# Half of W_down loaded one slot earlier, into memory shared with the mixer's q, k, v, differences and P

## The chip, the cores and the metric

The kernel runs on one Trainium2 chip, as the same program on its 8 cores, each with its own data and with nothing exchanged between them. The time is that of the slowest core, in microseconds of device time. A core has an engine for matrix products (PE, with its weight loads PEld), a vector engine (DVE), a scalar engine (ACT), a general one (POOL) and one that here only issues transfers (SP). They run side by side and meet through semaphores: an instruction raises one when it is done, and another engine waits until it has reached a value. Transfers run on 16 DMA engines per core. They are issued from SP, or from POOL where they convert float32 to bfloat16 on the way or add to what is at their destination.

## The reference

One layer of a decoder with 4096 prompt tokens per core (and 16 learned tokens ahead of them), and 16 further sequences of one token each per core that have caches:

```python
h = rms_norm(x, g_pre_mix)
q, k, v, u = mixer_projection(h, w_in, b_in)          # 1024 -> 512 + 128 + 128 + 512
attn = window_attention_prompt(q, k, v, sinks, slopes)  # each token reads itself and 128 before it
pool = multiscale_pool(u, 0, w_pool, pool_scale)        # trailing means over 2/4/8/16, minus the token
mix = concatenate([rms_norm(attn, g_attn_out), rms_norm(pool, g_pool_out)]) @ w_o
x = x + rms_norm(mix, g_post_mix)
up = rms_norm(x, g_pre_ffn) @ w_up                      # 1024 -> 2 * 2816
x = x + rms_norm(conv_ffn(up, conv_w, conv_b, w_down), g_post_ffn)
# conv_ffn: causal depthwise convolution of width 3, gelu(gate) * value, @ w_down (2816 -> 1024)
```

## The kernel before

The program has two stages. The **mixer** works through 33 blocks of 128 rows, one per slot p = 0 to 32 (`NSLOT` is 33): scores, softmax, attention times v, the pooling product, `W_o`, the norm after it, and the sum with x. That sum is a transfer that POOL issues (`add_x`, L1615): it reads the block of x from memory and adds it to `z` in place. When it has landed, SP stores `z` as rows of `y_prompt` (`store`, L1878). There are two buffers `z`.

The **FFN** works through 8 windows of 510 rows. In a window there are 22 units j: unit j makes two up-projections of 128 channels (gate and value, 8 matmuls of 512 columns each), `tap_unit` on ACT and `conv_unit` or `conv` on DVE apply the convolution, `gelu_unit` on ACT and `mul_unit` on POOL make the product, which goes to `a_sb[:, j, :]`. Each gate and value pair has two PSUM banks, in a ring of three pairs, so unit k of the up-projections waits for the convolution of unit k - 3. Then `down` multiplies four tiles of up to 128 rows by `W_down`, 22 matmuls for each half of the columns. Each tile's result is squared, scaled, and added to `y_prompt` (`tail_sq`, `tail`, POOL's `store`).

The first window is begun inside the mixer: its units 0 to 7 lie in slots 29 to 32 (`early_units`). So the mixer's last slots hold the FFN's first weights already. `W_up` is cut into four groups of units, (0 to 5), (6 to 11), (12 to 16) and (17 to 21), and each group is loaded in 8 parts by POOL (`load_up_part(q, r)`, L1699). Groups 0 and 1 have memory of their own, group 2 takes the place of `W_in`, and group 3 that of the pooling mixer's sums (`up3_free` waits until these are done).

`W_down` is loaded in two halves of 11 units (`load_wdn`, L2370), by POOL, at j = 11 and j = 12 of the first window; the first waits until the mixer's last `z` is made. Each half is 2816 KB in bfloat16 at its destination. In the first window `down` is cut so that two tiles do their first 11 units ahead of the wait for the second half.

The order on every engine is written out by hand. The parts of it that the change and the prediction touch:

- POOL in a slot from 29 on: `add_x(p - 2)`, loads of weights, small powers and sums; in slot 32 five loads of group 3 lie between the products of the early units.
- SP after the mixer: `store(32)` waits for the last `z<-xp`; behind it come `load_norm(4)` and `load_norm(5)` (L2418, rows of `y_prompt` for the norms of the next window), `g_post_ffn`, and then `turn(n)` (L2426), a transfer that transposes a normed block into `x1nT`.
- ACT in the first window: at j = 16, after the taps of unit 16, `norm_sq(4)` (L2114) waits for the block that `load_norm(4)` brought. The taps of unit 17 are behind it. `norm_sq(5)` waits for the transpose of block 4.
- PE in the first window: the units, then `down`. The first `down` waits until 20 of the 22 products are made (`a_mul`). The up-projections of the second window wait for all four transposes (`d_nT` at 64).

Of the kernel before, what the change touches and what calls it, by code (L numbers as in the profile page):

```python
# [12 lines left out]
D = 1024  # L13
# [30 lines left out]
def build_program():  # L44
# [51 lines left out]
    with contextlib.ExitStack() as top:  # L96
# [43 lines left out]
        qT1 = U[:, 4224:5248].bitcast(BF16).rearrange("p (i n) -> p i n", i=4)  # L140
        t.z = ring(top, "z", [128, D], F32, 2)
        t.ytmp = t.z

        b0 = sb(top, "block0", [128, 1024], F32)
        t.g_pre_ffn_bc = b0
# [148 lines left out]
        with contextlib.ExitStack() as s1:  # L294
            t.W_o = sb(s1, "W_o", [128, 8, D], BF16)
            t.W_pool = sb(s1, "W_pool", [128, 4, 128], BF16)
            t.rows = sb(s1, "rows", [26, 128], F32)
            t.fm = sb(s1, "fm", [128, 26], F32)
            t.fmq = sb(s1, "fmq", [128, 4], F32)
            t.qsc = sb(s1, "qsc", [128, 4], F32)  # L300
            t.ones = sb(s1, "ones", [128, 1], F32)
            t.sink_bc = sb(s1, "sink_bc", [128, 8], F32)
            t.nsink = sb(s1, "nsink", [128, 8], F32)
            t.b_v = sb(s1, "b_v", [128, 128], F32)
            t.b_k = sb(s1, "b_k", [128, 128], F32)
            t.g_post_mix_bc = sb(s1, "g_post_mix_bc", [128, D], F32)
            t.B = sb(s1, "B", [128, 256], BF16)
            t.cinv = sb(s1, "cinv", [128, 4, 16], F32)
            t.ssq = ring(s1, "ssq", [128, 4], F32, 6)
            t.xT = [xT0, xT1]  # L310
            t.qT = [sb(s1, "qT0", [128, 4, 512], BF16), qT1]
            t.kT = ring(s1, "kT", [128, 640], BF16, 2)
            t.dd = ring(s1, "dd", [128, 4, 512], BF16, 2)
            t.v = ring(s1, "v", [128, 128], BF16, 12)
            dd1 = t.dd[1][:].rearrange("p g n -> p (g n)").bitcast(F32)
            t.kv_out = dd1[:, 512:768]
            t.nm = ring(s1, "nm", [128, 8], F32, 2)
            t.den = ring(s1, "den", [128, 8], F32, 2)
            t.sd = ring(s1, "sd", [128, 8], F32, 2)
            t.es = ring(s1, "es", [128, 8], F32, 2)  # L320
            t.rd = ring(s1, "rd", [128, 8], F32, 2)
            t.P = ring(s1, "P", [128, 4, 256], BF16, 2)
            t.PT = ring(s1, "PT", [128, 8, 128], BF16, 2)
            t.attn = ring(s1, "attn_sb", [128, 512], F32, 2)
            t.mix_in = ring(s1, "mix_in", [128, D], BF16, 2)
            t.mixT = sb(s1, "mixT", [128, 8, 128], BF16)
            t.sq_out = sb(s1, "sq_out", [128, D], BF16)

            t.k0m = sb(s1, "k0m", [128, 16], BF16)
            t.k0f = sb(s1, "k0f", [128, 16], F32)  # L330
            t.meta_rows = sb(s1, "meta_rows", [128, 1], F32)
            t.v0 = sb(s1, "v_b0", [128, 128], BF16)
            t.us0 = sb(s1, "us0", [128, 4, NS], F32)
            t.ws0 = sb(s1, "ws0", [128, 4, NS], F32)
            t.B0 = sb(s1, "B0", [128, 3, 32], F32)
            t.C0 = sb(s1, "C0", [128, 2, 32], F32)
            t.E0 = sb(s1, "E0", [128, 32], F32)
            t.d0 = sb(s1, "d0", [128, 16], F32)
            t.sbias = sb(s1, "sbias", [128, 129], F32)
            t.sink_hb = sb(s1, "sink_hb", [128, 1], F32)  # L340
            t.vn_hb = sb(s1, "vn_hb", [128, 64], F32)
            t.sm = sb(s1, "sm", [128, 8], F32)

            t.St = early[:, 0:128]
            t.PTs = early[:, 128:256]
            t.OT = early[:, 256:384]
            t.qk0 = early[:, 384:512]
            t.Sall = early[:, 512:641]
            t.Pm = early[:, 644:773]
            t.o_hb = early[:, 832:896]  # L350
            t.attn0 = early[:, 1280:1792]
            t.pp_sb = dd1[:, 0:512]

            t.x0T = t.PT[0]
            t.raw = early[:, 10240:10528].rearrange("p (i b) -> p i b", b=32)
            t.b_kvu = t.z[0][:, 0:768]
            t.z0 = t.z[1][:, 0:768]
            t.wp_in = t.attn[0]
            t.ps_bc = t.attn[1]
            t.cw_in = t.win[2][:, 0:512].rearrange("p (i c) -> p i c", i=4)  # L360
            st = Names()
            st.banks = Banks()
            st.ring = {}
            st.dve = 0
            st.pl = 0
            st.out = 0
            st.out_p = 0
            mix_pe(nc.tensor, t, s, st)
            mix_act(nc.scalar, d, t, s, st)
            mix_dve(nc.vector, t, s, st)  # L370
            mix_pool(nc.gpsimd, d, t, s, st)
            mix_sp(nc.sync, d, t, s, st)

        with contextlib.ExitStack() as s2:
            t.W_dn = sb(s2, "W_dn", [128, NJ, D], BF16)
            t.g_post_ffn_bc = sb(s2, "g_post_ffn_bc", [128, D], F32)
            t.xb2 = sb(s2, "xb2", [128, D], BF16)
            t.ssq2 = ring(s2, "ssq_f", [128, 4], F32, 8)
# [1236 lines left out]
        pool.dma_start(out=z[:], in_=d.xp[(B - 1) * 128:B * 128, :], accum_op=ALU.add).then_inc(s.d_zx[p % 2], 16)  # L1615


def mix_pool(pool, d, t, s, st):
    def step(ins):
        st.pl += 1  # L1620
# [158 lines left out]
    for p in range(NSLOT):  # L1779
# [29 lines left out]
        elif p < NSLOT - 1:  # L1809
            if p == LATE:  # L1810
                pool.wait_ge(s.v_mm, 32)
            if p == 31:
                store_rows()
            add_x(p - 2)
            if p == 29:
                for r in range(4):
                    load_up_part(2, r)
            if p == 31:
                up3_free()
                load_up_part(3, 0)  # L1820
                load_up_part(3, 1)
            sink_diff(p + 1)
            f_pow(p)
            mix_in_late(p)
            den_sum(p + 1)
            if p < NSLOT - 2:
                g_pow(p - 1)
            if p == 30:
                for r in range(4, 8):
                    load_up_part(2, r)  # L1830
            if p == 31:
                load_up_part(3, 2)
        else:
            mul_unit(pool, t, s, 4)
            g_pow(p - 2)
            mul_unit(pool, t, s, 5)
            f_pow(p)
            add_x(p - 2)
            load_up_part(3, 3)
            mul_unit(pool, t, s, 0)  # L1840
            mul_unit(pool, t, s, 1)
            g_pow(p - 1)
            mul_unit(pool, t, s, 2)
            add_x(p - 1)
            load_up_part(3, 4)
            load_up_part(3, 5)
            mul_unit(pool, t, s, 3)
            mul_unit(pool, t, s, 6)
            load_up_part(3, 6)
            load_up_part(3, 7)  # L1850


def mix_sp(sp, d, t, s, st):
# [154 lines left out]
def ffn_pe(pe, t, s, st):  # L2008
# [15 lines left out]
    def down(w, i, j0=0, j1=NJ, halves=(0, 1)):  # L2024
        n = 4 * w + i
        M = tail_rows(n)
        for half in halves:
            bk = tail_banks(n)[half]
            if j0 == 0:
                before = claim(bk, s.t_y, 2 * tail_turn(n) + half + 1)  # L2030
                pe.wait_ge(before[0], before[1])
            for j in range(j0, j1):
                if i == 0 and half == 0 and j >= NJ - 2:
                    pe.wait_ge(s.a_mul, w * NJ + j + 1)
                elif i == 0 and half == 0 and j == 0:
                    pe.wait_ge(s.a_mul, w * NJ + NJ - 2)
                ins = pe.matmul(out=bank(t, bk)[0:M, :], lhsT=t.a_sb[:, j, i * 128:i * 128 + M],  # L2037
                                rhs=t.W_dn[:, j, half * 512:(half + 1) * 512], start=(j == 0), stop=(j == NJ - 1))
            if j1 == NJ:
                ins.then_inc(s.dn_mm, 1)  # L2040

# [13 lines left out]
    def mini_down():  # L2055
# [2 lines left out]
        pe.wait_ge(before[0], before[1])  # L2058
        for c in range(8):
            for j in range(NJ):  # L2060
                ins = pe.matmul(out=bank(t, TR2[0])[:, c * 32:(c + 1) * 32], lhsT=t.W_dn[:, j, c * 128:(c + 1) * 128],
                                rhs=t.a_m[:, j, :], start=(j == 0), stop=(j == NJ - 1))
        ins.then_inc(s.ym_mm, 1)

# [10 lines left out]
    for w in range(NWIN):  # L2075
# [11 lines left out]
        if w == 0:  # L2087

            pe.wait_ge(s.d_wdn[0], 16)
            down(0, 0, 0, NJ // 2)  # L2090
            down(0, 1, 0, NJ // 2)
            pe.wait_ge(s.d_wdn[1], 16)
            down(0, 0, NJ // 2, NJ)
            down(0, 1, NJ // 2, NJ)
        for i in range(2 if w == 0 else 0, 4):
            if w == LAST and i == 3:
                mini_down()
            if w == LAST and i == 3:
# [239 lines left out]
def ffn_pool(pool, d, t, s, st):  # L2338
# [24 lines left out]
            r = WOUT * (n // 4) + 128 * (n % 4)  # L2363
            pool.dma_start(out=d.y_prompt[r:r + M, :], in_=y[0:M, :], accum_op=ALU.add).then_inc(s.d_y[n % 2], 16)

    def load_wdn(i):
        if i == 0:
            pool.wait_ge(s.z, 2 * NSLOT)
            pool.wait_ge(s.out_p, 48)
        pool.dma_start(out=t.W_dn[:, 11 * i:11 * i + 11, :],  # L2370
                       in_=d.w_down[1408 * i:1408 * i + 1408, :].rearrange("(j p) n -> p j n", p=128)).then_inc(s.d_wdn[i], 16)

    for w in range(NWIN):
        for j in range(NEARLY if w == 0 else 0, NJ + 1):
            if w == 0 and j == 9:
# [2 lines left out]
                mul_unit(pool, t, s, w * NJ + j - 1)  # L2378
            if w == 0 and j == 10:
                add_x_of(pool, d, t, s, NSLOT - 1)  # L2380
            if w == 0 and j in (11, 12):
                load_wdn(j - 11)
            if j == 4 and w > 0:
                tail_power(4 * w - 1)
            if j == 6 and w > 0:
# [166 lines left out]
```

## Time and profile before

| what | us |
|---|---|
| median of 3 runs | 1386.53 (1384.0 to 1386.95) |
| the profiled execution, its own time | 1385.48 |
| its span (slowest core, 2) | 1384.4 |
| spans of the 8 cores | 1380.4 to 1384.4 |
| mean granted clock of PE, of the cores | 0.991 to 0.994 |
| PE busy | 1315.5 (95%) |
| DVE busy | 935.5 (68%) |
| ACT busy | 791.7 (57%) |
| POOL busy | 544.1 (39%) |

The mixer takes roughly the first 460 us of the span, and the FFN's windows the rest. An engine that is busy for a large share is not waiting often; what counts for the end is where PE sits idle, since the chain of work that ended last runs over PE for 74% of the span. The profile's clock column gives the share of full speed that PE was granted: 1.00 is 2.4 GHz and 0.50 is 1.2 GHz.

Sizes of the transfers, from the profile's list of issues: `z<-xp` 512 KB, `y_prompt<-z` 512 KB, `x_in<-y_prompt` 512 KB, `g_post_ffn_bc` 512 KB, a part of `W_up` 384 or 320 KB, a half of `W_down` 2816 KB. All are counted at the destination, where a weight is bfloat16.

### The profile page before, as it was taken

The page shows a single profiled execution, that of the slowest core. Times are in us where ns is not written, and L with a number is a line of the kernel's source. Part 1 is how long each engine was busy: PE and PEld are TensorE (multiplying, and loading weights), DVE is VectorE, ACT ScalarE, POOL GpSimd, SP SyncE. Part 2 cuts the span into 40 slices and gives each one's busy share as a digit, 9 for nine tenths or more (in the row PEclk, how much of TensorE's full clock was granted, in tenths as well). Part 3 has the DMA queues.
Part 4 walks back from the last instruction along what each step waited for, and adds up shares of the span by engine and source line. Part 5 has one row for each costly group of instructions (what it writes and reads, how often), then busy time and mean ns, then how long its engine had stood idle before and what let it go on. Part 6 is the DMA issues. An engine that isn't in the chain of part 4 may idle for free.

```text
span 1384.4 us, 27297 instructions; the slowest of 8 cores (1380.4 to 1384.4 us)
## 1 busy us (share of the span) xinstructions
PE 1315.5 (95%) x8184; PEld 671.3 (48%) x8330; DVE 935.5 (68%) x2016; ACT 791.7 (57%) x1716; POOL 544.1 (39%) x636
## 2 busy tenths in 40 slices
PE   4799999999998997999999999999999999999998
PEld 2455665555554443444544544444454454444454
DVE  3688777888898772685388188368548728827872
ACT  4679788899887551464366166256336516615631
POOL 1544554765564641243144144134324314423321
PEclk9999999999999999999999999999999999999999
DMA  8845446778768697223511412312321231133005
GB/s 265 264 124 138 114 119 155 165 169 192 157 126 165 137 184 142 46 61 77 100 39 48 67 16 63 60 22 55 62 31 39 69 46 31 43 40 50 0 19 76
DMA packets 81028, 130.71 MB, mean 94 GB/s; under 512 B 43657, under 2 KB 53095, under 8 KB 80820
## 3 DMA queue, kind: packets, MB, share of 16 engines
q0 software_dynamic: 20992, 50.77, 24.5%
q1 hardware_dynamic: 59324, 78.04, 19.7%
q8 instruction: 71, 1.16, 0.3%
q14 instruction: 73, 0.60, 0.1%
q10 hardware_dynamic: 568, 0.14, 0.1%
HBM read 104.52 MB, written 37.33 MB: 102 GB/s over the span
## 4 chain that ended last, share of the span: by engine, by line
PE 74%; DVE 7%; issue 6%; DMA 4%; ACT 4%; POOL 4%; DVEq 0%; SPq 0%; ACTq 0%; POOLq 0%
PE ps L551 38%; PE ps L2037 19%; PE ps L673 5%; PE ps L767 4%; DMA W_dn<-w_down 3%; DVE ps L1268 1%; POOL act_out L597 1%; ACT P L1002 1%; PE ps L858 1%; PE ps L714 1%; PE ps L663 1%; DVE z L1203 1%; ACT act_out L562 1%; DVE act_out L580 1%; PE ps L756 1%
## 5 line engine op out<-in xcount | busy, mean ns | idle before, releaser
L2210 DVE SCALAR_TENSOR_TENSOR act_out<-ps,cwb,act_out 128x510 f32<-128x510 f32 x672 | 462.9, 743 | 136.3 <-ACT act_out L562 132.7
L562 ACT ACTIVATE act_out<-ps,cwb 128x510 f32<-128x510 f32 x352 | 272.2, 774 | 252.1 <-PE ps L551 201.6
L597 POOL TENSOR_TENSOR act_out<-act_out 128x510 bf16<-128x510 f32 x176 | 231.4, 1317 | 391.1 <-ACT act_out L569 390.0
L2037 PE MATMUL ps<-W_dn,act_out 128*128 128x512 bf16 (+1 forms) x1389 | 308.8, 382 | 11.1 <-DMA W_dn<-w_down 9.0
L2037 PEld LDWEIGHTS ps<-W_dn,act_out 128*128 128x128 bf16 (+1 forms) x1408 | 151.5, 108 | 166.6 <-issue 18.2
L551 PE MATMUL ps<-xT,W_up 128*128 128x512 bf16 x750 | 167.1, 379 | 2.2 <-DVE act_out L580 1.2
L551 PE MATMUL ps<-x1nT,W_up 128*128 128x512 bf16 x752 | 165.1, 379 | 1.0 <-issue 0.2
L1002 ACT ACTIVATE P<-ps,nm 128x256 bf16<-128x256 f32 (+2 forms) x264 | 119.7, 468 | 22.1 <-DVE nm L1268 21.8
L2132 ACT ACTIVATE z<-ps 128x512 f32<-128x512 f32 (+1 forms) x62 | 36.8, 594 | 163.1 <-PE ps L2037 147.8
L767 PE MATMUL ps<-W_o,mixT 128*128 128x512 bf16 x499 | 122.6, 379 | 5.6 <-DVE z L1203 3.7
L1268 DVE CUSTOM_DVE_ANT_0 ps<-ps,B,nsink 128x256 f32<-128x256 f32 (+2 forms) x264 | 112.1, 477 | 11.5 <-PE ps L706 10.9
L551 PEld LDWEIGHTS ps<-x1nT,W_up 128*128 128x128 bf16 x768 | 75.0, 98 | 90.3
L569 ACT ACTIVATE act_out<-act_out 128x510 f32<-128x510 f32 x176 | 109.1, 621 | 15.0 <-DVE act_out L2210 13.7
L551 PEld LDWEIGHTS ps<-xT,W_up 128*128 128x128 bf16 x768 | 74.3, 98 | 89.2 <-issue 2.2
L2222 DVE TENSOR_TENSOR ssq_f<-ssq_f 128x1 f32<-128x1 f32 (+1 forms) x32 | 5.0, 156 | 133.7 <-ACT z L2132 131.7
L1667 POOL TENSOR_TENSOR up_pool<-up_pool 128x527 f32<-128x527 f32 (+2 forms) x80 | 87.3, 1091 | 11.7 <-ACT up_pool L987 3.2
L767 PEld LDWEIGHTS ps<-W_o,mixT 128*128 128x128 bf16 x528 | 48.1, 98 | 58.9 <-issue 11.0
L2348 POOL TENSOR_TENSOR stat<-stat,mhalf 128x1 f32<-128x1 f32 (+2 forms) x33 | 18.3, 555 | 145.1 <-DVE stat L418 145.0
L1626 POOL TENSOR_TENSOR stat<-stat,mhalf 128x2 f32<-128x2 f32 (+1 forms) x70 | 50.3, 719 | 56.8 <-DVE stat L418 54.1
L551 PE MATMUL ps<-xT,W_in 128*128 128x512 bf16 x313 | 69.3, 379 | 0.4
L551 PE MATMUL ps<-x1nT,up_pool 128*128 128x512 bf16 x313 | 69.3, 379 | 0.4
L551 PE MATMUL ps<-xT,up_pool 128*128 128x512 bf16 x312 | 69.3, 379 | 0.4
(233 smaller groups left out, 1727.4 us busy)
## 6 DMA issues: line engine op xcount, KB each, us to landing
z<-xp POOLq DMA_DIRECT2D x32, 512.0 KB, 5.5
y_prompt<-z SPq DMA_DIRECT2D x32, 512.0 KB, 4.1
act_out<-xp SPq DMA_DIRECT2D x31, 512.0 KB, 5.0
x_in<-y_prompt SPq DMA_DIRECT2D x28, 512.0 KB, 3.9
y_prompt<-z POOLq DMA_DIRECT2D x24, 512.0 KB, 6.1
W_up<-w_up POOLq DMA_DIRECT2D x16, 384.0 KB, 6.2
W_dn<-w_down POOLq DMA_DIRECT2D x2, 2816.0 KB, 40.2
W_up<-w_in SPq DMA_DIRECT2D x8, 640.0 KB, 15.3
```

The lines of the kernel that those rows point to most:

```text
L551: ins = pe.matmul(out=bank(t, bk), lhsT=up_weights(t, hv, j, c), rhs=t.x1nT[(k // NJ) % 2][:, c, :], start=(c == 0), stop=(c == 7))
L562: act.activation(out=cc_of(t, k, hv)[:, 0:WOUT], in_=bank(t, up_bank(k, hv))[:, 2:512], func=AF.Identity, bias=t.cwb[:, ch, 3:4], scale=t. ...
L569: act.activation(out=c, in_=c, func=AF.Gelu_apprx_tanh).then_inc(s.gelu, 1)
L597: pool.tensor_tensor(out=t.a_sb[:, j, 0:WOUT], in0=cc_of(t, k, 0)[:, 0:WOUT], in1=cc_of(t, k, 1)[:, 0:WOUT], op=ALU.mult).then_inc(s.a_mul, 1)
L673: ins = pe.matmul(out=bank(t, bk), lhsT=t.W_in[:, c, c0:c0 + 128], rhs=t.xT[sn % 2][:, c, :], start=(c == 0), stop=(c == 7))
L767: ins = pe.matmul(out=bank(t, bk), lhsT=t.mixT[:, c, :], rhs=t.W_o[:, c, half * 512:(half + 1) * 512], start=(c == 0), stop=(c == 7))
L1002: act.activation(out=t.P[half][:, n, k0:256], in_=bank(t, QKB[j])[:, i * 256 + k0:(i + 1) * 256], func=AF.Exp, bias=t.nm[p % 2][:, h:h + 1 ...
L1268: ins = dve.tensor_tensor_reduce(out=bank(t, QKB[j])[:, i * 256 + k0:(i + 1) * 256], in0=bank(t, QKB[j])[:, i * 256 + k0:(i + 1) * 256], i ...
L1626: pool.tensor_tensor(out=out, in0=in_, in1=m, op=ALU.pow).then_inc(done, 1)
L1667: ins = pool.tensor_tensor(out=dst[:, lo:528], in0=src[:, lo:528], in1=src[:, lo - sh:528 - sh], op=ALU.add)
L2037: ins = pe.matmul(out=bank(t, bk)[0:M, :], lhsT=t.a_sb[:, j, i * 128:i * 128 + M], rhs=t.W_dn[:, j, half * 512:(half + 1) * 512], start=(j ...
L2210: dve.scalar_tensor_tensor(out=c, in0=bank(t, up_bank(k, hv))[:, i:i + WOUT], scalar=t.cwb[:, hv * NJ + j, i:i + 1], in1=c, op0=ALU.mult, ...
```

## The change

The tensors qT (first buffer), kT, dd, v and P of the mixer are moved into one block of memory, `down_mix`, of 11264 bfloat16 a partition. The same block holds the first half of `W_down`. The second half has its own memory among the FFN's tensors. `load_wdn(0)` is now issued in slot 32, behind `add_x(31)`, and waits for the last product with v, the last pooling product, and the stores that read from the block. `load_wdn(1)` is issued at j = 11.

The parts of `W_up` move: group 2's parts 4 to 7 from slot 30 to 29; group 3's parts 0 to 3 to slot 30, and parts 4 to 7 to slot 31. None is left in slot 32, where there had been five.

In the first window, three tiles do their first 11 units ahead of the wait for the second half of `W_down`, where it had been two.

```diff
@@ -140,6 +140,15 @@
         qT1 = U[:, 4224:5248].bitcast(BF16).rearrange("p (i n) -> p i n", i=4)
         t.z = ring(top, "z", [128, D], F32, 2)
         t.ytmp = t.z
+
+        M = sb(top, "down_mix", [128, 11264], BF16)
+        t.W_dn = [M[:].rearrange("p (j n) -> p j n", j=11)]
+        t.qT = [M[:, 0:2048].rearrange("p (i n) -> p i n", i=4), qT1]
+        t.kT = [M[:, 2048 + 640 * i:2688 + 640 * i] for i in range(2)]
+        t.dd = [M[:, 3328 + 2048 * i:5376 + 2048 * i].rearrange("p (g n) -> p g n", g=4) for i in range(2)]
+        dd1 = M[:, 5376:7424].bitcast(F32)
+        t.v = [M[:, 7424 + 128 * i:7552 + 128 * i] for i in range(12)]
+        t.P = [M[:, 8960 + 1024 * i:9984 + 1024 * i].rearrange("p (n k) -> p n k", n=4) for i in range(2)]
 
         b0 = sb(top, "block0", [128, 1024], F32)
         t.g_pre_ffn_bc = b0
@@ -308,18 +317,12 @@
             t.cinv = sb(s1, "cinv", [128, 4, 16], F32)
             t.ssq = ring(s1, "ssq", [128, 4], F32, 6)
             t.xT = [xT0, xT1]
-            t.qT = [sb(s1, "qT0", [128, 4, 512], BF16), qT1]
-            t.kT = ring(s1, "kT", [128, 640], BF16, 2)
-            t.dd = ring(s1, "dd", [128, 4, 512], BF16, 2)
-            t.v = ring(s1, "v", [128, 128], BF16, 12)
-            dd1 = t.dd[1][:].rearrange("p g n -> p (g n)").bitcast(F32)
             t.kv_out = dd1[:, 512:768]
             t.nm = ring(s1, "nm", [128, 8], F32, 2)
             t.den = ring(s1, "den", [128, 8], F32, 2)
             t.sd = ring(s1, "sd", [128, 8], F32, 2)
             t.es = ring(s1, "es", [128, 8], F32, 2)
             t.rd = ring(s1, "rd", [128, 8], F32, 2)
-            t.P = ring(s1, "P", [128, 4, 256], BF16, 2)
             t.PT = ring(s1, "PT", [128, 8, 128], BF16, 2)
             t.attn = ring(s1, "attn_sb", [128, 512], F32, 2)
             t.mix_in = ring(s1, "mix_in", [128, D], BF16, 2)
@@ -372,7 +375,7 @@
             mix_sp(nc.sync, d, t, s, st)
 
         with contextlib.ExitStack() as s2:
-            t.W_dn = sb(s2, "W_dn", [128, NJ, D], BF16)
+            t.W_dn.append(sb(s2, "W_dn1", [128, 11, D], BF16))
             t.g_post_ffn_bc = sb(s2, "g_post_ffn_bc", [128, D], F32)
             t.xb2 = sb(s2, "xb2", [128, D], BF16)
             t.ssq2 = ring(s2, "ssq_f", [128, 4], F32, 8)
@@ -1615,6 +1618,18 @@
         pool.dma_start(out=z[:], in_=d.xp[(B - 1) * 128:B * 128, :], accum_op=ALU.add).then_inc(s.d_zx[p % 2], 16)
 
 
+def load_wdn(pool, d, t, s, i):
+
+    if i == 0:
+        pool.wait_ge(s.pv, NSLOT)
+        pool.wait_ge(s.pool_mm, NSLOT)
+    else:
+        pool.wait_ge(s.z, 2 * NSLOT)
+    pool.wait_ge(s.out_p, 48)
+    pool.dma_start(out=t.W_dn[i][:],
+                   in_=d.w_down[1408 * i:1408 * i + 1408, :].rearrange("(j p) n -> p j n", p=128)).then_inc(s.d_wdn[i], 16)
+
+
 def mix_pool(pool, d, t, s, st):
     def step(ins):
         st.pl += 1
@@ -1816,38 +1831,38 @@
                 for r in range(4):
                     load_up_part(2, r)
             if p == 31:
-                up3_free()
-                load_up_part(3, 0)
-                load_up_part(3, 1)
+                load_up_part(3, 4)
+                load_up_part(3, 5)
             sink_diff(p + 1)
             f_pow(p)
             mix_in_late(p)
             den_sum(p + 1)
             if p < NSLOT - 2:
                 g_pow(p - 1)
-            if p == 30:
+            if p == 29:
                 for r in range(4, 8):
                     load_up_part(2, r)
+            if p == 30:
+                up3_free()
+                for r in range(4):
+                    load_up_part(3, r)
             if p == 31:
-                load_up_part(3, 2)
+                load_up_part(3, 6)
+                load_up_part(3, 7)
         else:
             mul_unit(pool, t, s, 4)
             g_pow(p - 2)
             mul_unit(pool, t, s, 5)
             f_pow(p)
             add_x(p - 2)
-            load_up_part(3, 3)
             mul_unit(pool, t, s, 0)
             mul_unit(pool, t, s, 1)
             g_pow(p - 1)
             mul_unit(pool, t, s, 2)
             add_x(p - 1)
-            load_up_part(3, 4)
-            load_up_part(3, 5)
+            load_wdn(pool, d, t, s, 0)
             mul_unit(pool, t, s, 3)
             mul_unit(pool, t, s, 6)
-            load_up_part(3, 6)
-            load_up_part(3, 7)
 
 
 def mix_sp(sp, d, t, s, st):
@@ -2035,7 +2050,7 @@
                 elif i == 0 and half == 0 and j == 0:
                     pe.wait_ge(s.a_mul, w * NJ + NJ - 2)
                 ins = pe.matmul(out=bank(t, bk)[0:M, :], lhsT=t.a_sb[:, j, i * 128:i * 128 + M],
-                                rhs=t.W_dn[:, j, half * 512:(half + 1) * 512], start=(j == 0), stop=(j == NJ - 1))
+                                rhs=t.W_dn[j // 11][:, j % 11, half * 512:(half + 1) * 512], start=(j == 0), stop=(j == NJ - 1))
             if j1 == NJ:
                 ins.then_inc(s.dn_mm, 1)
 
@@ -2058,7 +2073,7 @@
         pe.wait_ge(before[0], before[1])
         for c in range(8):
             for j in range(NJ):
-                ins = pe.matmul(out=bank(t, TR2[0])[:, c * 32:(c + 1) * 32], lhsT=t.W_dn[:, j, c * 128:(c + 1) * 128],
+                ins = pe.matmul(out=bank(t, TR2[0])[:, c * 32:(c + 1) * 32], lhsT=t.W_dn[j // 11][:, j % 11, c * 128:(c + 1) * 128],
                                 rhs=t.a_m[:, j, :], start=(j == 0), stop=(j == NJ - 1))
         ins.then_inc(s.ym_mm, 1)
 
@@ -2087,12 +2102,12 @@
         if w == 0:
 
             pe.wait_ge(s.d_wdn[0], 16)
-            down(0, 0, 0, NJ // 2)
-            down(0, 1, 0, NJ // 2)
+            for i in range(3):
+                down(0, i, 0, NJ // 2)
             pe.wait_ge(s.d_wdn[1], 16)
-            down(0, 0, NJ // 2, NJ)
-            down(0, 1, NJ // 2, NJ)
-        for i in range(2 if w == 0 else 0, 4):
+            for i in range(3):
+                down(0, i, NJ // 2, NJ)
+        for i in range(3 if w == 0 else 0, 4):
             if w == LAST and i == 3:
                 mini_down()
             if w == LAST and i == 3:
@@ -2363,13 +2378,6 @@
             r = WOUT * (n // 4) + 128 * (n % 4)
             pool.dma_start(out=d.y_prompt[r:r + M, :], in_=y[0:M, :], accum_op=ALU.add).then_inc(s.d_y[n % 2], 16)
 
-    def load_wdn(i):
-        if i == 0:
-            pool.wait_ge(s.z, 2 * NSLOT)
-            pool.wait_ge(s.out_p, 48)
-        pool.dma_start(out=t.W_dn[:, 11 * i:11 * i + 11, :],
-                       in_=d.w_down[1408 * i:1408 * i + 1408, :].rearrange("(j p) n -> p j n", p=128)).then_inc(s.d_wdn[i], 16)
-
     for w in range(NWIN):
         for j in range(NEARLY if w == 0 else 0, NJ + 1):
             if w == 0 and j == 9:
@@ -2378,8 +2386,8 @@
                 mul_unit(pool, t, s, w * NJ + j - 1)
             if w == 0 and j == 10:
                 add_x_of(pool, d, t, s, NSLOT - 1)
-            if w == 0 and j in (11, 12):
-                load_wdn(j - 11)
+            if w == 0 and j == 11:
+                load_wdn(pool, d, t, s, 1)
             if j == 4 and w > 0:
                 tail_power(4 * w - 1)
             if j == 6 and w > 0:
```

## Rows read from the trace of the kernel before

**Rows 1.** Timeline of PE, about the first `down`: start, us, engine, line, operation.

```profile
458.37 0.61 PE L756 MATMUL ps<-ident_b,mix_in 128*128 128x128 bf16 x8 [2.01 <-DVE mix_in L1313]
...
495.07 17.43 PE L551 MATMUL ps<-xT,up_pool 128*128 128x512 bf16 x78
514.51 11.34 PE L2037 MATMUL ps<-W_dn,act_out 128*128 128x512 bf16 x43 [2.01 <-DMA W_dn<-w_down]
...
532.83 30.24 PE L2037 MATMUL ps<-W_dn,act_out 128*128 128x512 bf16 x130 [6.97 <-DMA W_dn<-w_down]
```

**Rows 2.** The chain that ended last, the same stretch: start, us, what.

```profile
484.72 47.97 DMA W_dn<-w_down
```

**Rows 3.** Stretches: engines' busy time, then granted clock, DMA share, GB/s.

```profile
455.00:460.00 5.00, 2.99 (x21) 1.45 (x19) 4.89 (x5) 2.41 (x5) 2.99 (x4) 1.00 0.85 142
515.00:520.00 5.00, 5.00 (x17) 1.90 (x16) 2.04 (x3) 0.63 (x1) 1.95 (x2) 0.66 1.11 168
530.00:535.00 5.00, 2.17 (x6) 0.83 (x7) 1.44 (x2) 1.15 (x2) 0.55 (x1) 0.50 0.31 102
```

**Rows 4.** Timeline of POOL, slots 30 to 32 and the first window.

```profile
422.24 0.94 POOL L1615 DMA_DIRECT2D z<-xp  x1 [5.08 <-DVE z L1203]
...
431.47 2.95 POOL L1699 DMA_DIRECT2D W_in<-w_up  x4
...
443.38 0.78 POOL L1699 DMA_DIRECT2D up_pool<-w_up  x1
445.13 1.26 POOL L597 TENSOR_TENSOR act_out<-act_out 128x510 bf16<-128x510 f32 x1 [0.96 <-DVE act_out L580]
...
454.19 1.03 POOL L1699 DMA_DIRECT2D up_pool<-w_up  x1
...
462.85 0.94 POOL L1615 DMA_DIRECT2D z<-xp  x1 [1.33 <-DVE z L1203]
...
479.65 0.95 POOL L1615 DMA_DIRECT2D z<-xp  x1 [2.59 <-DVE z L1203]
...
481.54 1.43 POOL L2370 DMA_DIRECT2D W_dn<-w_down  x1
...
511.12 1.52 POOL L597 TENSOR_TENSOR act_out<-act_out 128x510 bf16<-128x510 f32 x1 [1.77 <-ACT act_out L569]
```

**Rows 5.** Issue to landing of the two halves of W_down (L2370).

```profile
DMA to landing us min/median/max: 32.5/40.2/48.0
```

**Rows 6.** Issue to landing of z<-xp (L1615): issued at 462.85, then at 479.65.

```profile
DMA to landing us min/median/max: 6.4/6.4/6.4
DMA to landing us min/median/max: 6.2/6.2/6.2
```

**Rows 7.** Issue to landing: four parts issued 431.47 to 434.42; z<-xp issued at 436.51.

```profile
DMA to landing us min/median/max: 5.6/8.6/10.2
DMA to landing us min/median/max: 10.3/10.3/10.3
```

**Rows 8.** Two stretches, columns as in rows 3, read for GB/s.

```profile
493.00:494.00 1.00, 1.00 (x7) 0.41 (x6) 1.00 (x2) 0.34 (x1) 0.44 (x1) 1.00 1.13 301
508.50:511.50 3.00, 3.00 (x16) 1.35 (x15) 3.00 (x6) 1.98 (x3) 1.23 (x2) 1.00 1.08 153
```

**Rows 9.** Timelines of SP, ACT and DVE about the norm of block 4.

```profile
486.43 0.94 SPq L2418 DMA_DIRECT2D x_in<-y_prompt  x2
...
499.51 1.06 ACT L2114 ACTIVATE xb<-x_in 128x1024 bf16<-128x1024 f32 x1 [3.40 <-DMA x_in<-y_prompt]
...
502.61 2.06 DVE L2210 SCALAR_TENSOR_TENSOR act_out<-ps,cwb,act_out 128x510 f32<-128x510 f32 x3 [0.43 <-ACT act_out L562]
```

**Rows 10.** ACT and SP: tile 0's second square, block 7's transpose and its landing.

```profile
539.42 0.60 ACT L2132 ACTIVATE z<-ps 128x512 f32<-128x512 f32 x1 [1.69 <-PE ps L2037]
...
554.19 1.24 SPq L2426 DMA_TRANSPOSE x1nT<-xb  x1
DMA to landing us min/median/max: 3.1/3.1/3.1
```

## The prediction

> **What bounds the kernel now.** I first read the shares by engine (PE is busy for 95%, and the chain of waits runs over PE for 74% of the span), then the chain in order of time, to see where it leaves PE for long. It does so once: from 484.72 it lies for 47.97 us on the transfer of the second half of `W_down` [rows 2]. Then PE's timeline there [rows 1]. PE ends the units of the first window at 495.07 + 17.43 = 512.50, waits 2.01 us for the first half, works 11.34 us on the first units of two tiles, waits 6.97 us for the second half, and works from 532.83 for 30.24 us. Its second window can start at about 562.9 (the end less 0.17, as the next matmul overlaps the tail of the last). Last the clock [rows 3]: 0.66 in 515 to 520 and 0.50 in 530 to 535, so after both pauses PE works for a while at 1.2 GHz. After a pause of the same 2.01 us at 458.37 [rows 1] it stays at 1.00 [rows 3].
>
> 80 matmuls from 495.07 take 17.43 us; without the 0.38 of the last one that is 0.216 a matmul. At it the two tiles' 44 matmuls would be 9.5 us and took 11.34 (1.8 lost), and the 132 after the second wait would be 28.5 and took 30.1 (1.6 lost). The loss is 2.0 + 7.0 + 1.8 + 1.6 = 12.4 us. The rest of the kernel behind it is PE working without such a gap, so what is gained here reaches the end.
>
> **W_down earlier: the gain.** The first `down` must wait for 20 products in any case, and the 20th is made at 511.12 + 1.52 = 512.64 [rows 4]. From there 176 matmuls (4 tiles of 44) at 0.216 are 38.0 us: 550.6, against 562.9. So 12.3 us is all that these loads can give. Half 0 is now issued behind `add_x(31)`, at 462.85 [rows 4] instead of 481.54, and half 1 at 481.54 instead of 484.72. Three first halves (66 matmuls, 14.2 us) stand ahead of the wait for half 1, so that PE asks for it at 512.64 + 14.2 = 526.9 or later.
>
> **What the early load is in the way of.** POOL's transfers land in the order of their issue. The `z<-xp` of 436.51 was issued behind four parts of W_up and took 10.3 us, that is to 446.8, 2.9 us behind the last part (at most 433.7 + 10.2 = 443.9) [rows 4, 7]; with nothing ahead one takes 6.2 to 6.4 [rows 6]. The halves of `W_down` land 18.7 us apart (481.54 + 32.5 = 514.0 and 484.7 + 48.0 = 532.7) [rows 2, 4, 5]. After the change, the last block's `z<-xp`, issued at 479.65, stands behind half 0. This one is waited for: SP stores that z first, and only then issues `x_in<-y_prompt` for block 4 (486.43), which ACT waits for at 499.51, 3.40 us already [rows 9]. ACT has the taps of unit 17 and all later ones behind that wait.
>
> When does half 0 land? `z<-xp` of slot 31 lands at 462.85 + 6.4 = 469.25, or 0.7 sooner (below): 468.6. Alone on the engines a half moves at 153 GB/s (508.5 to 511.5) [rows 8]: 2816 KB are 2.88 MB, so 18.8 us. SP's store of that z falls into it: 0.52 MB at 301 GB/s, the rate of a stretch full of such copies [rows 8], is 1.7 us. Then the last `z<-xp` at 2.9. Sum: 468.6 + 18.8 + 1.7 + 2.9 = 492.0, against 479.65 + 6.2 = 485.85. Delay: 6.1 us. SP's store and block load keep their length, since half 1 lies beside them now as half 0 did. Bounds: at 301 GB/s, half 0 would take 9.6 us and the delay would be nothing; at the 32.5 us of [rows 5] from an issue at 462.8 it lands at 495.3 and the z at 498.2, a delay of 12.3. I take 6.1, as the 153 is this very transfer with nothing beside it.
>
> What PE sees of it: unit 20 needs the convolution of unit 17's gate, done by 502.61 + two thirds of 2.06 = 504.0 [rows 9], while PE would start unit 20 at 512.50 - 2 x 3.45 = 505.6 (16 matmuls a unit), so 1.6 us of the delay are slack there. But the chain ACT, DVE, POOL to the 20th product has no slack: it moves from 512.64 to 518.7. PE stands idle for some 5 us before unit 20 and some 2 us before `down`.
>
> **Clock.** One pause cost 1.8, one 1.6, one nothing (above). I take 1.7 for the two new ones together, with 0 and 3.4 as ends.
>
> **The end of the window.** 518.7 + 38.0 + 1.7 = 558.4 against 562.9: 4.5 us gained. Half 1 starts at 492.0, and has four copies of 0.5 MB beside it (z, two x blocks, `g_post_ffn`; 7 us at 301 GB/s): 492.0 + 18.8 + 7 = 518; PE asks for it at 518.7 + 14.2 = 532.9. Its wait is gone, with 15 us of cover; past those, each us late is a us lost.
>
> **The parts of W_up.** No work is added; 3 us of issue time move from slot 30 to 29 and the same comes back (four parts, 2.95 us [rows 4]). In slot 29 POOL stands idle for 5.08 us ahead of 422.24, so they fit. In slot 31 one more issue (0.78) goes behind 443.38, ahead of a product that waited 0.96 us for DVE at 445.13: it fits. In slot 32 the issue at 454.19 (1.03, overlapping) goes; the products of two early units come 0.7 us sooner, and DVE's `mix_in`, which PE waits 2.01 us for [rows 1], is held while POOL works there. I take 0.7 of that wait as gone (0 to 1.0). It moves the whole chain of slot 32, that z too, and it is in the 468.6 above. If the covers were gone, the price would be 3 and 0.8 us. The `z<-xp` of 422.24 now stands behind four parts (some 10.3 instead of 5.5 us), but its buffer is wanted only two slots later.
>
> **The waits in front of half 0.** POOL is held by none: both last products precede PE's transpose of `mix_in` at 458.37 [rows 1], and the stores from the block were issued ahead of the `z<-xp` that landed by 446.8. Behind the load on POOL are products 3 and 6, and for them one issue (some 1.4 us, as at 481.54 [rows 4]) stands where there were two of W_up (about 0.75 each). Nothing.
>
> **Three first halves.** The same 176 matmuls in another order. Tiles 1 to 3 finish closer together: from tile 0's end to the end of `down` there are 88 matmuls (19.0 us), where it had been 110. Behind tile 0's end hangs the norm of blocks 6 and 7: from its second square at 539.42 to the landing of block 7's transpose at 554.19 + 3.1 = 557.3 it is 17.9 us [rows 10], and the second window waits for it. So 1.1 us of cover are left. I take nothing, up to 2 us lost.
>
> **The sum.** 12.3 - 6.1 - 1.7 = 4.5 us, from 1385.5 of the profiled execution (span 1384.4) to 1381.0. The median of the runs shown is 1386.5, 1.0 above it, so 1382.0.
>
> The rule of the Trainium skill that bears on this is in "DMA: Bandwidth & Descriptors", section "Queues, rings and completion order": each DMA engine takes turns between the queues that have work, and within one ring it takes descriptors in order. By that rule the last `z<-xp` can't pass half 0, and the sum is 1382; by the row of it before (6.2 us, nothing ahead), it would be the first rival below. The trace agrees with the rule at the 10.3 us of [rows 7].
>
> **Rivals.**
>
> 1. *No delay.* The last z lands before 488 or so, since the load moves faster than 153 GB/s or the z gets by. For it: 301 GB/s is reached where copies run alone, and unit 20 has 1.6 us of slack. Against: 153 GB/s, and 10.3 us behind four parts. Time: 1386.5 - 12.3 = 1374.2. Chance 0.12.
>
> 2. *Slower: the norm of block 4 becomes the bound.* Half 0 takes the 32.5 us that it takes now, the z lands at 498.2, ACT stands 12.3 us longer, and both pauses cost clock: 512.64 + 12.3 + 38.0 + 3.4 = 566.3, 3.4 later than 562.9. Time 1389.9. It decides once delay and clock are over 12.3 together. For it: the one row that has a half with copies beside it. Against: beside half 0 there will be one copy, not four. Chance 0.10.
>
> 3. *The gain is given back at the second window.* Mechanism as forecast, but the transpose of block 7 is late by 2 us and the clock costs 3.4: 12.3 - 6.1 - 3.4 - 2 = 0.8. Time 1385.7. Chance 0.10.
>
> **Numbers.** The forecast has the remaining 0.68. Its own range: delay 3.5 to 9, clock 0 to 3.4, so a gain of 8.8 to -0.1: 1377.7 to 1386.6. The stated range is 1376.0 to 1387.0; beyond it are the rivals 1 and 2, which is 0.2. Counted against 0.2% (2.8 us, about what a measurement of this kernel tells from no change): of the forecast's 0.68, 0.53 is over it and 0.15 within; with rival 1 faster is 0.65, with rival 3 the same is 0.25, and slower is 0.10.
>
> **What would show it.** Right: no wait of PE for `W_dn`; ACT's wait for `x_in` at unit 16 grown from 3.4 to about 9.5; PE idle before unit 20 and before `down`; the last `z<-xp` with about 12 us to landing instead of 6.2; the second window's first unit at about 558.4. Wrong: that z at 6 us (rival 1), over 17 us (rival 2), a wait of PE for a transpose ahead of the second window (rival 3), or a wait for half 1.

## The result, and the profile after

The changed kernel took 1380.03 us (median of 5 runs), the kernel before 1385.26 beside it. The comparison gives a ratio of 0.9952, with an interval of 0.9936 to 0.9968: 6.6 us faster (4.4 to 8.9). In two of the five runs (1552.46 and 1592.9 us) the four cores of one die had a lower granted clock, 0.83 to 0.87; the ratio leaves these out, and 1380.03 is the longest of the other three (1378.09, 1379.01, 1380.03). Measured again later, the same kernel came to 0.9951 (below).

The chain that ended last, in order of time, from the profile of the changed kernel (start, us, what; its slowest core is 7):

```profile
478.52 13.24 DMA z<-xp
491.82 0.33 SPq L1893
492.35 12.29 DMA x_in<-y_prompt
505.11 0.58 issue
...
516.34 1.52 POOL act_out L600
517.86 0.14 issue
518.00 38.15 PE ps L2052 x176
```

The chain had lain for 47.97 us on the second half of `W_down` [rows 2]. It now lies on the last `z<-xp`, on SP, on the block load behind it, and then steps between ACT and POOL up to the 20th product. From there PE does its 176 matmuls of `down` in one piece. The timelines of that stretch on PE, ACT, DVE and POOL, and the loads of POOL (start, us, engine, line, operation):

```profile
494.75 10.52 PE L554 MATMUL ps<-xT,up_pool 128*128 128x512 bf16 x48
509.37 8.36 PE L554 MATMUL ps<-xT,up_pool 128*128 128x512 bf16 x32 [4.10 <-DVE act_out L2225]
518.00 14.40 PE L2052 MATMUL ps<-down_mix,act_out 128*128 128x512 bf16 x66 [0.27 <-POOL act_out L600]
532.24 14.41 PE L2052 MATMUL ps<-W_dn,act_out 128*128 128x512 bf16 x66
...
555.98 41.60 PE L554 MATMUL ps<-x1nT,W_up 128*128 128x512 bf16 x192
```

```profile
504.72 1.06 ACT L2129 ACTIVATE xb<-x_in 128x1024 bf16<-128x1024 f32 x1 [8.93 <-DMA x_in<-y_prompt]
...
507.82 2.06 DVE L2225 SCALAR_TENSOR_TENSOR act_out<-ps,cwb,act_out 128x510 f32<-128x510 f32 x3 [0.43 <-ACT act_out L565]
...
462.75 1.42 POOL L1629 DMA_DIRECT2D down_mix<-w_down  x1
...
478.52 0.93 POOL L1618 DMA_DIRECT2D z<-xp  x1 [2.56 <-DVE z L1206]
...
480.39 1.44 POOL L1629 DMA_DIRECT2D W_dn<-w_down  x1
```

The landings after issue, of half 0, of the last `z<-xp`, and of half 1:

```profile
DMA to landing us min/median/max: 26.3/26.3/26.3
DMA to landing us min/median/max: 13.2/13.2/13.2
DMA to landing us min/median/max: 36.3/36.3/36.3
```

The reader sees four things beside [rows 1, 4, 6, 9]. PE has no wait for `W_dn` any more. ACT's wait for the block at unit 16 has grown from 3.40 to 8.93 us. PE pauses 4.10 us before unit 20, where it had no pause. And the second window begins at 555.98, not at 562.9. Over all eight cores, the mean of its beginning moved from 560.5 to 553.4: 7.1 us.

### The profile page after: what moved, and what is told of

It reads as the page before. It is cut to its first block, busy times and chain, and to the rows that moved or that the text cites. A ratio compares the mean times of both kernels' runs of the same rounds, so it can differ in the third digit from the quotient of the medians.

```text
span 1377.9 us, 27446 instructions; the slowest of 8 cores (1374.2 to 1377.9 us)
## 1 busy us (share of the span) xinstructions
PE 1322.0 (96%) x8330; PEld 669.9 (49%) x8330; DVE 934.7 (68%) x2016; ACT 792.3 (57%) x1716; POOL 544.9 (40%) x636
## 4 chain that ended last, share of the span: by engine, by line
PE 77%; DVE 6%; issue 5%; ACT 4%; POOL 4%; DMA 3%; SPq 0%; DVEq 0%; ACTq 0%; POOLq 0%
PE ps L554 36%; PE ps L2052 20%; PE ps L770 6%; PE ps L676 6%; POOL act_out L600 2%; PE ps L717 2%; ACT act_out L565 1%; DVE ps L1271 1%; PE ps L861 1%; ACT act_out L572 1%; ACT down_mix L1005 1%; PE ps L666 1%; DMA z<-xp 1%; PE ps L709 1%; DMA x_in<-y_prompt 1%
## 5 line engine op out<-in xcount | busy, mean ns | idle before, releaser
L2052 PE MATMUL ps<-W_dn,act_out 128*128 128x512 bf16 (+1 forms) x704 | 162.5, 379 | 1.6 <-POOL act_out L600 1.6
L2052 PE MATMUL ps<-down_mix,act_out 128*128 128x512 bf16 (+1 forms) x704 | 161.6, 379 | 0.3 <-POOL act_out L600 0.3
L1005 ACT ACTIVATE down_mix<-ps,nm 128x256 bf16<-128x256 f32 (+2 forms) x264 | 120.0, 469 | 22.1 <-DVE nm L1271 21.8
L1271 DVE CUSTOM_DVE_ANT_0 ps<-ps,B,nsink 128x256 f32<-128x256 f32 (+2 forms) x264 | 112.0, 476 | 11.5 <-PE ps L709 11.0
L572 ACT ACTIVATE act_out<-act_out 128x510 f32<-128x510 f32 x176 | 109.1, 621 | 15.0 <-DVE act_out L2225 13.7
L2052 PEld LDWEIGHTS ps<-W_dn,act_out 128*128 128x128 bf16 (+1 forms) x704 | 75.5, 107 | 80.1 <-issue 4.4
L2052 PEld LDWEIGHTS ps<-down_mix,act_out 128*128 128x128 bf16 (+1 forms) x704 | 75.3, 107 | 75.5 <-issue 0.7
```

Of the source, the lines that this page charges most:

```text
L572: act.activation(out=c, in_=c, func=AF.Gelu_apprx_tanh).then_inc(s.gelu, 1)
L1005: act.activation(out=t.P[half][:, n, k0:256], in_=bank(t, QKB[j])[:, i * 256 + k0:(i + 1) * 256], func=AF.Exp, bias=t.nm[p % 2][:, h:h + 1 ...
L1271: ins = dve.tensor_tensor_reduce(out=bank(t, QKB[j])[:, i * 256 + k0:(i + 1) * 256], in0=bank(t, QKB[j])[:, i * 256 + k0:(i + 1) * 256], i ...
```

## The experiments

All ratios are to the kernel before, measured beside it on the same chip. A time given as measured is the median of all runs; a difference in us is worked out from the ratios, at 1387 us for the kernel before. The first four and the last two ran on one chip, the other four on another. The numbers in a profile are those of the slowest core of the profiled execution.

**The changed kernel again.**

> The changed kernel as it is, for comparison on the same chip. It measured 0.9952 of the kernel before (0.9936 to 0.9968), so 1378.6 us here if the kernel before takes 1385.3.

Measured: 1380.1, ratio 0.9951 (0.9937 to 0.9965).

**Block loads ahead of the last z's store.** SP after the mixer:

```diff
-    store(NSLOT - 1)
     sp.wait_ge(s.d_new, 48)
...
     load_norm(4)
     load_norm(5)
+    sp.wait_ge(s.d_zx[(NSLOT - 1) % 2], z_dmas(NSLOT - 1))
+    sp.dma_start(out=d.y_prompt[31 * 128:32 * 128, :], in_=t.z[(NSLOT - 1) % 2][:]).then_inc(...)
```

> The changed kernel with one edit on SP: the two block loads for the norms of blocks 4 and 5 are issued ahead of the store of the last z, so that they no longer wait for the last z<-xp. Theory (of the 12.3 us that the loads of W_down can give, what is missing went into the delay of block 4 behind half 0): ACT's wait of 8.9 us at unit 16 and PE's pause of 4.1 us before unit 20 go, down starts at about 512.6 instead of 518.0, and the time falls by 5.4 us against the changed kernel. Rival (the missing part went elsewhere: into the denser end of down, the clock, or the moved parts of W_up): ACT's wait goes, and the time moves by less than 1 us.

Measured: 1374.1, ratio 0.9909 (0.9894 to 0.9925), so 5.8 us less than the changed kernel. In its profile, SP issues the blocks at 477.11, ACT does not wait for the block at all, and PE goes from its units straight into `down`:

```profile
477.11 0.87 SPq L2425 DMA_DIRECT2D x_in<-y_prompt  x2
496.35 0.34 SPq L2440 DMA_DIRECT2D y_prompt<-z  x1
...
493.78 17.43 PE L554 MATMUL ps<-xT,up_pool 128*128 128x512 bf16 x78
511.05 14.41 PE L2051 MATMUL ps<-down_mix,act_out 128*128 128x512 bf16 x65
```

The last z is even later than in the changed kernel (18.8 us to its landing, against 13.2): the block loads now run beside half 0, which took 32.0 us instead of 26.3. But PE waits for nothing that hangs on that z. The theory stands, the rival falls.

**Half 0 in two transfers.** On POOL, 6 of the 11 units of half 0 stay in slot 32, the other 5 go behind the last `z<-xp` (j = 11), and half 1 moves from j = 11 to j = 12. PE waits for both parts. From the edit:

```diff
-            load_wdn(pool, d, t, s, 0)
+            load_wdn(pool, d, t, s, 0, 0, 6)
...
-            if w == 0 and j == 11:
-                load_wdn(pool, d, t, s, 1)
+            if w == 0 and j == 11:
+                load_wdn(pool, d, t, s, 0, 6, 11)
+            if w == 0 and j == 12:
+                load_wdn(pool, d, t, s, 1)
```

> The changed kernel with half 0 of W_down in two transfers: 6 of its 11 units in slot 32, the other 5 behind the last z<-xp. Theory (the transfers of POOL land in the order of issue, so the z is late by what is left of half 0): 6/11 of 19 us is 10.4, so the part lands at about 481 and the z at about its old 485; ACT's wait returns to 3 to 4 us, PE's pause before unit 20 goes, 5 us less than the changed kernel; half 1 lands near 521 and is asked for at 526.9. Rival (a z is late beside any load of W_down, whatever the order): z still takes 10 us or more to land and the time stays with the changed kernel.

Measured: 1373.1, ratio 0.9901 (0.9885 to 0.9917), 6.9 us less than the changed kernel. The landing of its last `z<-xp`, then ACT's row at unit 16, whose wait for the block is 1.0 us:

```profile
DMA to landing us min/median/max: 5.5/5.5/5.5
...
496.64 1.06 ACT L2130 ACTIVATE xb<-x_in 128x1024 bf16<-128x1024 f32 x1 [0.99 <-DMA x_in<-y_prompt]
```

The same bytes of `W_down` are loaded; only what lies ahead of the z on POOL's queue was changed, and the z was back from 13 us to 5.5. The first part had been issued at 462.61 and took 17.3 us, so it landed at 479.9, and the z at 483.8. The rival falls. The two ways of taking the wait away differ by 1.1 us, which is within both intervals.

**Both halves of W_down late, the rest as changed.** `load_wdn(0)` goes back to j = 11 and `load_wdn(1)` to j = 12.

> The changed kernel with both halves of W_down issued where they were before (j = 11 and 12), the rest as changed: memory, parts of W_up a slot sooner, three first halves. Theory (the gain comes from the early issue of half 0): PE waits 2 us for half 0 again and, as a third tile adds 4.7 us of cover, about 2 us instead of 7 for half 1; with 1.8 + 1.6 us of clock it keeps some 5 us of the gain over the kernel before, about as much as the changed kernel nets. Rival (early issue is what all of the gain hangs on): no more than 1 us faster than the kernel before.

Measured: 1381.4, ratio 0.9958 (0.9943 to 0.9973): 5.8 us faster than before, only 1.0 short of the whole change. The rival falls. PE waits for both halves again, 5.7 us in all against 9.0 in [rows 1]:

```profile
513.77 14.40 PE L2051 MATMUL ps<-down_mix,act_out 128*128 128x512 bf16 x65 [2.14 <-DMA down_mix<-w_down]
531.75 16.09 PE L2051 MATMUL ps<-W_dn,act_out 128*128 128x512 bf16 x64 [3.57 <-DMA W_dn<-w_down]
```

The theory's 5 us came, but the rest for half 1 was 3.6 us and not 2: the first 66 matmuls ran at full clock this time (14.40 us, or 0.216 each), so that PE was there earlier. In [rows 1] 1.8 us of lost clock had stood in place of that much waiting.

**Two tiles instead of three.** The changed kernel with `range(2)` for both loops of first and second halves.

> The changed kernel with two tiles' first halves ahead of the wait for half 1, as before the change, instead of three. Theory: half 1 lands at 516.7 and is asked for at 518.0 + 9.5 = 527.5, so the third tile's cover is not used here; the time is that of the changed kernel within 1 us. Rival (the third tile carries part of the gain also beside the early load, as it seems to when the loads are late): 2 us or more slower than the changed kernel.

Measured: 1380.6, ratio 0.9956 (0.9943 to 0.9969), the changed kernel's within 0.7 us. PE has no wait for half 1. Beside the early load, the third tile covers nothing.

**The kernel before with three tiles.** The same edit the other way, alone.

> The kernel before with only the third tile's first half moved ahead of the wait for half 1. Theory: 22 matmuls are 4.7 us of cover against a wait of 7.0, so a wait of 2.3 is left, and the time falls by 4.7 us, to 0.9966 of the kernel before: most of what the whole change nets. Rival (the time goes with the early load): less than 1.5 us.

Measured: 1381.1, ratio 0.9957 (0.9945 to 0.9970): 6.0 us faster (4.2 to 7.6). So a change of loop bounds, with no load moved, gives most of what the whole change gives. PE's timeline:

```profile
514.24 14.40 PE L2037 MATMUL ps<-W_dn,act_out 128*128 128x512 bf16 x65 [1.67 <-DMA W_dn<-w_down]
533.08 25.59 PE L2037 MATMUL ps<-W_dn,act_out 128*128 128x512 bf16 x108 [4.43 <-DMA W_dn<-w_down]
558.95 21.31 PE L551 MATMUL ps<-x1nT,W_up 128*128 128x512 bf16 x96 [0.29 <-DMA x1nT<-xb]
```

The wait left is 4.4 us and not the expected 2.3, again since the matmuls ahead of it ran at full clock. The last row has the third rival's wait, for block 7's transpose: 0.29 us. The traces give this run less than the ratio does: its second window begins at 558.95, 4.0 us before the 562.90 of [rows 1], where it begins at 555.98 in the changed kernel and at 557.04 in the repeat of it.

**The kernel before with SP's edit alone.**

> The kernel before with only SP's edit of e1: the two block loads issued ahead of the store of the last z. Theory: ACT's wait of 3.4 us at unit 16 goes, but PE has 1.6 us of slack there and the waits for W_down stand behind it, so the time is the same within 1 us. Rival (the block's wait costs time in any order): 3 us faster.

Measured: 1386.3, ratio 0.9997 (0.9988 to 1.0005): no change. The same edit that is worth 5.8 us beside the early load is worth nothing without it. In its profile ACT has no wait for the block, and PE waits 9.04 us in one piece for half 1. It shows one thing more. Nothing lies ahead of the last z on POOL's queue here, and yet it took 9.6 us instead of 6.2, and 8.0 to 10.2 us over the eight cores: SP's two block loads, issued 0.5 us ahead of it on this core, run beside it. Order on its own queue is thus not all that makes a small transfer late.

**Parts of W_up in their old slots.** The changed kernel with POOL's part loads where they had been, four of them behind half 0.

> The changed kernel with the parts of W_up in the slots they had before: five of group 3 in slot 32, four of them behind half 0 of W_down on POOL's queue. Theory (order of issue): these four land behind half 0, at about 489 + 4 x 3 = 501, PE wants group 3 at 494.8 for unit 17 and waits some 6 us; the last z<-xp lands behind them, at about 504 instead of 491.7, and ACT's wait grows by 12 us: 10 us or more slower than the changed kernel. Rival (the parts pass half 0): within 2 us of the changed kernel.

Measured: 1389.7, ratio 1.0022 (1.0013 to 1.0032): 9.8 us slower than the changed kernel, and slower than the kernel before. PE's timeline:

```profile
499.69 12.21 PE L554 MATMUL ps<-xT,up_pool 128*128 128x512 bf16 x47 [3.76 <-DMA up_pool<-w_up]
519.63 9.09 PE L554 MATMUL ps<-xT,up_pool 128*128 128x512 bf16 x31 [7.73 <-DVE act_out L2226]
528.55 14.41 PE L2053 MATMUL ps<-down_mix,act_out 128*128 128x512 bf16 x65
```

The landing of its last z:

```profile
DMA to landing us min/median/max: 20.6/20.6/20.6
```

Issued at 481.3, it landed at 501.9, and ACT waited 17.8 us for the block. The move of W_up's parts is thus no side matter: without it the early load costs more than it gives. PE's wait was expected at 6 us and came as 3.8; ACT's was expected to grow by 12 and grew by 8.9. The parts landed some 2 us sooner than I had worked out, and PE and ACT came to their waits 1.1 and 1.4 us later.

**Half 0 in two transfers, two tiles.**

> Half 0 in two transfers as in e2, and two tiles' first halves instead of three. In e2, half 1 landed at 483.3 + 36.3 = 519.6 and two tiles would ask for it at 511.9 + 9.5 = 521.4. Theory (once the loads are early and the z is not late, the third tile covers nothing): the time of e2 within 1 us. Rival (the 1.8 us of margin are too few on some core): 1 to 3 us slower than e2.

Measured: 1373.2, ratio 0.9901 (0.9884 to 0.9917), the same as with three tiles. As expected.

**Both cures.**

> Both cures at once: half 0 in two transfers (e2) and the block loads ahead of the last z's store (e1). Theory: both take away the same wait, so together they give what one gives: the time of e2 within 1 us, near 0.990 of the kernel before. Rival (each leaves a part of the delay): 1 us or more faster than e2.

Measured: 1373.0, ratio 0.9899 (0.9885 to 0.9914), the same as half 0 in two transfers alone. The two edits take away one and the same wait. The versions at 0.990 are faster than both the kernel before and the changed one.

## Why the prediction was right, and where it was not

It said 1382.0, within 1376.0 to 1387.0, and faster with a chance of 0.65; measured 1380.03. As a gain it said 4.5 us, and the ratio gives 6.6 (4.4 to 8.9). By its own steps:

- **What bounds.** The loss of 12.4 us at the loads of `W_down`, of which 12.3 can be had: confirmed by the runs in which the new delay is gone as well. They gain 12.6 us (block loads ahead) and 1387 x (1 - 0.9901) = 13.7 us (11.5 to 16.0; half 0 in two), about the 12.3 and the 0.7 of `mix_in`. How the 12.4 is made up holds for core 2 of that execution only: on the seven other cores of the same execution the 44 matmuls took 9.66 us, with no clock lost, and the wait for half 1 was 6.81 to 8.84 us. The 1.8 us of clock was time in which PE would otherwise have waited for half 1.
- **The delay of the last z.** Worked out from issue order and the 153 GB/s of [rows 8]: half 0 at 489.1, the z at 492.0. Measured: 462.75 + 26.3 = 489.1 and 478.52 + 13.2 = 491.7. That half 0 is met to 0.1 us is in part luck: the z ahead of it landed at 462.12 + 6.0 = 468.1 and not at 468.6, and half 0 took 0.5 us more behind it. ACT's wait was to be about 9.5 and was 8.9; PE's pause some 5 and was 4.1; `down` was to begin at 518.7 and began at 518.0. That this is the mechanism is shown by the two runs that take it away in different ways, and by the one that makes it longer. The Trainium skill ("DMA: Bandwidth & Descriptors", section "Two DMAs through the same engine are not ordered") says that within one queue of a DMA engine transfers are started, though not necessarily finished, in order. Four landings agree with it: 13.2 behind half 0, 5.5 behind six units of it, 20.6 behind half 0 and four parts, 6.2 with nothing ahead. The 9.6 us of the run with SP's edit alone do not follow from the order on one queue, and the prediction had no term for them.
- **`mix_in`.** PE's wait was to shrink by 0.7: it went from 2.01 to 1.28, and was 2.2 in the run with the parts of W_up in their old slots.
- **The clock: the term that was mis-sized.** I put 1.7 us on the path, and on the core of the rows above it was 0. The clock did fall after the new pause, but what it slowed were the matmuls of units 20 and 21, and behind them PE had to wait for the 20th product anyway. Two cores of the repeat of the changed kernel show it. Core 1, PE, and core 2, PE:

```profile
507.36 7.07 PE L554 MATMUL ps<-xT,up_pool 128*128 128x512 bf16 x32 [3.06 <-DVE act_out L2225]
515.99 14.19 PE L2052 MATMUL ps<-down_mix,act_out 128*128 128x512 bf16 x65 [1.56 <-POOL act_out L600]
```

```profile
507.45 8.75 PE L554 MATMUL ps<-xT,up_pool 128*128 128x512 bf16 x32 [2.98 <-DVE act_out L2225]
516.07 14.19 PE L2052 MATMUL ps<-down_mix,act_out 128*128 128x512 bf16 x65
```

  The stretch from 508 to 512 on the same two cores, granted clock in the third column from the end:

```profile
508.00:512.00 4.00, 4.00 (x20) 1.86 (x19) 3.88 (x6) 2.59 (x4) 2.75 (x3) 1.00 0.95 152
```

```profile
508.00:512.00 4.00, 4.00 (x13) 1.46 (x11) 3.88 (x7) 2.69 (x5) 2.66 (x3) 0.57 1.07 197
```

  Core 1 kept the full clock and then waited 1.56 us; core 2 ran part of it at 1.2 GHz (0.57 over the four us), took 1.7 us longer for the same 32 matmuls, and waited for nothing. Both began `down` at the same distance from unit 20. My own sum had the 2 us of pause before `down` and a clock loss beside it; one covers the other. With the term at 0 and `down` at 518.0, the sum gives 518.0 + 38.0 = 556.0, which is what the row shows, and 6.9 us gained instead of 4.5.

  The cover is those 1.56 us and no more. On the slowest core of that same run, core 6, the pause was longer, and so was the loss. PE and POOL (the 20th product):

```profile
509.57 9.65 PE L554 MATMUL ps<-xT,up_pool 128*128 128x512 bf16 x31 [5.47 <-DVE act_out L2225]
519.05 11.17 PE L2052 MATMUL ps<-down_mix,act_out 128*128 128x512 bf16 x50
...
516.53 1.52 POOL L600 TENSOR_TENSOR act_out<-act_out 128x510 bf16<-128x510 f32 x1 [1.77 <-ACT act_out L572]
```

  The product was made at 518.05, and `down` began 1.0 us later, against 0.14 in the rows of the changed kernel: 0.9 us of clock on the path. In the two-tile run, read in the same way, it was 1.2 us. So the term is 0 to 1.2 us by these three executions, where I had 1.7.
- **Three first halves.** "Nothing" was right as an addition to the early load (two tiles: the same). But I had not asked what this part would give by itself, and so credited the gain to the early load. Alone it gives 6.0 us, and the early loads without it (the two-tile run) give 6.1: both act on the same waits, and the whole change has 6.6 to 6.8. What the early load adds to the third tile is 0.6 to 1.0 us by the ratios, within the intervals, and 1.9 to 3.0 us by where the second window begins in the traces; how much it is stays open. It is small because the early load makes a wait of its own in place of those that it removes.
- **The parts of W_up.** I priced their move by the issue time on POOL only, and their cover held. Their place on the queue was worth 9.8 us beside the early load, a term that the prediction does not have. Without the early load their move gains nothing that shows: the run with both halves late has it and three tiles (0.9958), the run with three tiles alone does not have it (0.9957).
- **Block 7's transpose.** I left 1.1 us of cover. It landed at 551.45 + 4.0 = 555.45, against PE's end of `down` at 556.15: 0.7 left. It did not cost time on this core.
- **Rivals.** The first (no delay) was refuted by the landing of 13.2. The 301 GB/s that it rested on is from a stretch of 1 us in which half 0 was under way too, so it was not the rate of copies alone. The second (over 12.3 us of delay) was reached only with the parts of W_up behind half 0. The third showed only as the 0.29 us above, and as 0.43 us on core 5 of the run with half 0 in two.

Not settled is why the clock fell after some pauses and not after others, and whether the 1.1 us between the two ways of taking the wait away are real.

## What to carry to other kernels

Here a large load issued early made each small one behind it on the same queue late (13.2 us instead of 6.2). Before moving a load forward, list the transfers behind it, and follow the one that an engine waits for; then split the large load around it, or take what doesn't need the small one out from behind it. Look at the other queues too: two block loads issued beside it made the same z 3.4 us later. When a change has several parts that act on the same wait, time each alone: here the loop bounds gave 6.0 of 6.6 us, and the early load paid off only after the new wait was taken away (13.7 us). And a clock loss counts only by what it exceeds the wait that would have stood at the end of the slowed work: here 1.56 us were free.

## What the hardware showed that I had not expected

A pause of about the same length mostly cost clock and sometimes didn't, in the same place of the program. After 2.01 us before `down`, 44 matmuls took 11.34 us instead of 9.5 [rows 1]; after 2.14 us in the run with late loads, and 1.67 in the run with three tiles alone, 66 matmuls took 14.40, which is 0.216 each and full speed. On the cores 1 and 2 above, pauses of 3.06 and 2.98 us ended in 1.00 and 0.57. Over the 16 cores of the two profiled executions of the changed kernel, the pause before unit 20 was 2.05 to 5.47 us; behind it the 32 matmuls took 7.07 us on two cores (pauses of 2.05 and 3.06) and 8.36 to 9.65 on the other 14 (the shortest pause 2.22).
